# Order of the expert items in a mixture-of-experts layer: large ones right behind the fixed item, the other small ones last

### Which function is being tuned?

```python
logits = (h @ w_router + b_router)
top_l, top_e = lax.top_k(logits, MOE_TOPK)              # 2 of 8
gates = softmax(top_l)
# assignments sorted by expert; for the rows of each expert e:
out = (silu(x @ w1[e]) * (x @ w3[e])) @ w2[e]           # w1, w3: 1024 x 3584; w2: 3584 x 1024
y = segment_sum(out * gate, token)
```

### What does the change do?

Each engine loops over the large items first and over the small ones behind them, and the queue of loads follows the same order. Since the place of an item in the run (w) and its place among its kind (q for small, d for large) now differ, waits on things that only small items make count by q. What an item computes is as before.

```diff
@@ items
+            n_large = eng.value_load(n_items[0:1, 1:2], min_val=0, max_val=MAX_LARGE)
+            with eng.Fori(0, MAX_LARGE) as d:
+                with eng.If(n_large > d):
+                    large(d, d + 1)
+                eng.nop()
             n_small = eng.value_load(n_items[0:1, 0:1], min_val=0, max_val=MAX_SMALL)
             with eng.Fori(0, MAX_SMALL) as d:
                 with eng.If(n_small > d):
-                    small(d)
-                eng.nop()
-            n_large = eng.value_load(n_items[0:1, 1:2], min_val=0, max_val=MAX_LARGE)
-            with eng.Fori(0, MAX_LARGE) as d:
-                with eng.If(n_large > d):
-                    large(d, eng.value_load(n_items[0:1, 0:1], min_val=0, max_val=MAX_SMALL))
+                    small(d + 1, eng.value_load(n_items[0:1, 1:2], min_val=0, max_val=MAX_LARGE) + d + 1)
                 eng.nop()
@@ pe (act and dve alike)
-            def small(w, first=False):
+            def small(q, w, first=False):
                 for n in range(ES):
                     if n == 0:
-                        pe.wait_ge(ev("small_x_ready"), w + 1)
+                        pe.wait_ge(ev("small_x_ready"), q + 1)
...
-                        rows_small(w + 1, (b,))
+                        rows_small(q + 1, (b,))
...
-                        cols_small(w + 1)
+                        cols_small(q + 1)
...
-            last = items(pe, lambda: small(0, first=True), lambda d: small(d + 1),
-                         lambda d, n_small: large(d, n_small + d + 1))
+            last = items(pe, lambda: small(0, 0, first=True), small, large)
@@ sp
-            n_more = sp.value_load(n_items[0:1, 3:4], min_val=0, max_val=LIST)
-            with sp.Fori(0, LIST - 1) as i:
-                with sp.If(n_more > i):
-                    e = sp.value_load(expert_of[0:1, bass.ds(i, 1)], min_val=0, max_val=NE - 1)
-                    for s in range(ES):
-                        expert(e, i + 1, s)
-                sp.nop()
+            n_small = sp.value_load(n_items[0:1, 0:1], min_val=0, max_val=MAX_SMALL)
+            n_large = sp.value_load(n_items[0:1, 1:2], min_val=0, max_val=MAX_LARGE)
+            for count, most, ahead, at in ((n_large, MAX_LARGE, 0, n_small), (n_small, MAX_SMALL, n_large, 0)):
+                with sp.Fori(0, most) as d:
+                    with sp.If(count > d):
+                        e = sp.value_load(expert_of[0:1, bass.ds(at + d, 1)], min_val=0, max_val=NE - 1)
+                        for s in range(ES):
+                            expert(e, ahead + d + 1, s)
+                    sp.nop()
```

More of the change, by code:

```diff
@@ L1333, in small @@
                             if p == NCH - 1:
-                                keep_rows_small(w + 1)
+                                keep_rows_small(q + 1)
                             act.activation(g_cols[:, 0:256 * wide], t_b[:, 0, 0:256 * wide], ACT.Silu).then_inc(ev("moe_silu_ready"), 1)
                         if n == min(TURN_AT[p] + WBUF + 2, ES - 2):
-                            act.wait_ge(ev("moe_g_ready"), NCH * w + p + 1)
+                            act.wait_ge(ev("moe_g_ready"), NCH * q + p + 1)
                             g = g_buf[:, p % 2, 0:512 * wide].rearrange("p (t s n) -> p t s n", s=2, n=SMALL)
@@ L1340, in small @@
                                .then_inc(ev("moe_g_hi_ready"), 1)
-                keep_small(w + 1)
+                keep_small(q + 1)
             def large(d, w):
@@ L1363, in _ @@
             keep_small(0)
-            last = items(act, lambda: small(0, first=True), lambda d: small(d + 1),
-                         lambda d, n_small: large(d, n_small + d + 1))
+            last = items(act, lambda: small(0, 0, first=True), small, large)
             keep_out(last)
@@ L2015, in _, with select_small @@
             announce("moe_list_ready")
-            def select_small(w):
-                dve.wait_ge(ev("small_rows_filled"), 2 * w)
-                c = dve.value_load(column_of[0:1, bass.ds(w - 1, 1)], min_val=0, max_val=COLUMNS - 1)
+            def select_small(q):
+                dve.wait_ge(ev("small_rows_filled"), 2 * q)
+                c = dve.value_load(column_of[0:1, bass.ds(q - 1, 1)], min_val=0, max_val=COLUMNS - 1)
                 dve.tensor_copy(rank_c[:, :], rank_w[:, :, bass.ds(c, 1)].rearrange("p i o -> p (i o)")).then_inc(small_step, 1)
-                dve.wait_ge(small_step, 2 * w + 1)
+                dve.wait_ge(small_step, 2 * q + 1)
                 for i in range(3):
@@ L2025, in select_small, with large_column, select_large @@
                 last.then_inc(ev("small_sel_ready"), 1)
-            def select_large(d, w):
-                c = dve.value_load(column_of[0:1, bass.ds(w - 1, 1)], min_val=0, max_val=COLUMNS - 1)
+            def large_column(d):
+                return dve.value_load(column_of[0:1, bass.ds(first_large + d, 1)], min_val=0, max_val=COLUMNS - 1)
+            def select_large(d):
+                c = large_column(d)
                 dve.tensor_copy(rank_m[:, :], rank_w[:, :, bass.ds(c, 1)].rearrange("p i o -> p (i o)")).then_inc(ev("moe_large_step"), 1)
@@ L2064, in small @@
                             dve.wait_ge(ev("moe_gs_filled"), w)
-                            c = dve.value_load(column_of[0:1, bass.ds(w - 1, 1)], min_val=0, max_val=COLUMNS - 1)
+                            c = dve.value_load(column_of[0:1, bass.ds(q - 1, 1)], min_val=0, max_val=COLUMNS - 1)
                             dve.tensor_copy(gate_c[:, :], gate_w[:, :, bass.ds(c, 1)].rearrange("p i o -> p (i o)")).then_inc(small_step, 1)
-                            dve.wait_ge(small_step, 2 * w + 2)
+                            dve.wait_ge(small_step, 2 * q + 2)
                         gated(iota_twice, rank_c)
@@ L2072, in small @@
                         dve.wait_ge(ev("moe_gsel_ready"), w + 1)
-                        select_small(w + 1)
+                        select_small(q + 1)
                     for p, (j, wide) in enumerate(CHUNKS):
                         if n == min(TURN_AT[p] + WBUF + 1, ES - 2):
-                            dve.wait_ge(ev("moe_silu_ready"), NCH * w + p + 1)
+                            dve.wait_ge(ev("moe_silu_ready"), NCH * q + p + 1)
                             dve.wait_ge(ev("moe_gT_filled"), 2 * (NCH * w + p) + 2)
@@ L2102, in large @@
                         dve.wait_ge(ev("large_rows_filled"), 2 * d + 2)
-                        select_large(d + 1, w + 1)
+                        select_large(d + 1)
                     for p, (j, wide) in enumerate(CHUNKS):
@@ L2113, in large @@
                                               g_buf[:, p % 2, 0:512 * wide].bitcast(F32), ALU.subtract).then_inc(ev("moe_g_lo_ready"), 1)
-            select_large(0, dve.value_load(n_items[0:1, 0:1], min_val=0, max_val=MAX_SMALL) + 1)
-            last = items(dve, lambda: small(0, first=True), lambda d: small(d + 1),
-                         lambda d, n_small: large(d, n_small + d + 1))
+            first_large = dve.value_load(n_items[0:1, 0:1], min_val=0, max_val=MAX_SMALL)
+            select_large(0)
+            last = items(dve, lambda: small(0, 0, first=True), small, large)
             add_y(last, 0)
```

### Where does the old version spend its time?

The page is one execution under the profiler, slowest core; times in us unless marked ns, Lnnn a source line. Parts: engine busy times, 40 slices in busy tenths (PEclk is TensorE's granted clock), DMA queues, the critical chain, the costliest instruction groups (busy, mean ns, idle before and its releaser), DMA issues.

```text
span 1949.2 us, 26587 instructions
## 1 busy us (share of the span) xinstructions
PE 1807.9 (93%) x9702; PEld 1444.8 (74%) x9702; DVE 1506.6 (77%) x1568; ACT 1200.3 (62%) x1115; POOL 18.2 (1%) x73
## 2 busy tenths in 40 slices
PE   7898799999999789999999999999999999999997
PEld 4666479998887666777677677767777787787775
DVE  4777364555897589898998989899788787887884
ACT  2234154434456268787887878788666677676673
POOL 1000000000000000000000000000000000000000
PEclk8889799999899779999999999999999999999998
DMA  9587876555725169999999999999999899998970
GB/s 338 206 283 282 301 229 204 190 170 182 237 94 210 46 230 381 381 390 397 378 390 386 379 381 397 396 376 394 349 335 368 288 349 325 332 355 315 336 286 23
DMA packets 221527, 579.23 MB, mean 297 GB/s; under 512 B 10478, under 2 KB 73398, under 8 KB 221437
## 3 DMA queue, kind: packets, MB, share of 16 engines
q1 hardware_dynamic: 220429, 573.98, 80.7%
q0 software_dynamic: 1024, 4.25, 0.7%
HBM read 574.79 MB, written 4.35 MB: 297 GB/s over the span
## 4 chain that ended last, share of the span: by engine, by line
PE 67%; DVE 14%; issue 8%; ACT 7%; DMA 2%; DVEq 1%; SPq 0%; ACTq 0%; PEldq 0%
PE banks L961 19%; PE banks L491 14%; PE banks L949 13%; DVE w_lo L1894 9%; ACT w_hi L1273 4%; PE banks L772 3%; PE banks L919 3%; PE banks L792 2%; PE banks L905 1%; PE banks L865 1%; DMA ring<-in_ada_w_dram 1%; PE banks L883 1%; PE banks L547 1%; PE banks L567 1%; PE banks L530 1%
## 5 line engine op out<-in xcount | busy, mean ns | idle before, releaser
L1894 DVE TENSOR_TENSOR w_lo<-ring,w_hi 128x2048 fp32r<-128x2048 f32 x420 | 949.8, 2289 | 164.6 <-ACT w_hi L1273 164.6
L1273 ACT CAST w_hi<-ring 128x2048 fp32r<-128x2048 f32 x420 | 798.3, 1913 | 290.1 <-PE banks L961 175.5
L961 PE MATMUL banks<-w_hi,x_s 128*128 128x512 f32 x672 | 279.7, 416 | 43.1 <-DVE w_lo L1894 40.1
L949 PE MATMUL banks<-w_hi,g_buf 128*128 128x512 f32 x784 | 286.8, 406 | 9.7 <-DVE w_lo L1894 8.5
L961 PE MATMUL banks<-w_hi,x_m 128*128 128x512 f32 x896 | 288.6, 398 | 2.2 <-DVE w_lo L1894 2.2
L961 PE MATMUL banks<-w_lo,x_s 128*128 128x512 f32 x672 | 267.3, 398 | 0.0
L949 PE MATMUL banks<-w_lo,g_buf 128*128 128x512 f32 x560 | 221.2, 395 | 0.0
L1426 DVE TENSOR_TENSOR w_lo<-ring,w_hi 128x1024 fp32r<-128x1024 f32 x124 | 143.8, 1204 | 84.3 <-ACT w_hi L1094 83.5
L961 PEld LDWEIGHTS banks<-w_hi,x_s 128*128 128x128 f32 x672 | 127.2, 189 | 106.3 <-DVE w_lo L1894 76.5
L1094 ACT CAST w_hi<-ring 128x1024 fp32r<-128x1024 f32 x124 | 121.7, 1034 | 131.7 <-PE banks L491 59.0
L961 PEld LDWEIGHTS banks<-w_hi,x_m 128*128 128x128 f32 x896 | 168.3, 188 | 42.9 <-DVE w_lo L1894 2.7
(11 more groups left out here) (377 smaller groups left out, 2052.6 us busy)
## 6 DMA issues: line engine op xcount, KB each, us to landing
ring<-in_moe_w_dram SPq DMA_DIRECT2D x420, 1024.0 KB, 7.1
ring<-in_ada_w_dram SPq DMA_DIRECT2D x48, 1024.0 KB, 7.0
ring<-in_ffn_w_dram SPq DMA_DIRECT2D x30, 1024.0 KB, 5.4
ring<-in_attn_w_qkv_dram SPq DMA_DIRECT2D x12, 1024.0 KB, 10.2
ring<-in_conv_w_pw_dram SPq DMA_DIRECT2D x12, 1024.0 KB, 12.3
ring<-in_cache_k_dram SPq DMA_DIRECT2D x16, 512.0 KB, 7.8
ring<-in_cache_v_dram SPq DMA_DIRECT2D x16, 512.0 KB, 6.4
ring<-in_attn_w_o_dram SPq DMA_DIRECT2D x4, 1024.0 KB, 7.8
```

The costliest lines, as they stand in the source:

```text
L949: mm = pe.matmul(out_b[:, b, :], g, y, start=(p == 0 and t == 0 and i == 0), stop=(p == NCH - 1 and t == 2 * last + 1 and i == len(g_passe ...
L961: mm = pe.matmul(bk[:, b, :], x, y, start=(k == 0 and i == 0), stop=(k == KC - 1 and i == len(x_passes(k, hi, lo)) - 1), skip_group_check= ...
L1273: act.copy(w_unit(n)[0], ring[:, pos_of(n), :]).then_inc(ev("moe_hi_ready"), 1)
L1894: dve.tensor_tensor(lo, ring[:, pos_of(n), :], hi.bitcast(F32), ALU.subtract).then_inc(ev("moe_lo_ready"), 1)
```

### How long did it take before?

| what | value |
|---|---|
| time, median of 3 runs | 1951.68 us (1949.75 to 1955.5) |
| profiled execution | 1950.96 us, span 1949.2 us |
| PE busy | 1807.9 us (93%) |
| DVE busy | 1506.6 us (77%) |
| ACT busy | 1200.3 us (62%) |
| expert loads | 420 of 1024 KB, mean 297 GB/s over the whole span |
| passes of w_lo with x_s (small items), L961 | 672 matmuls |
| passes of w_lo with x_m (large items), L961 | 448 matmuls |

### What happened to the run time?

The kernel needs nearly the same time, 0.22% less.

| | before | after |
|---|---|---|
| time, median of 12 runs each | 1952.73 us | 1947.72 us |
| ratio, 95% interval | | 0.9978 (0.9969 to 0.9987) |
| profiled execution | 1950.96 us, span 1949.2 us | 1944.83 us, span 1943.1 us |
| first output copied (end of the fixed item) | 817.6 us | 814.9 us |
| last output copied | 1916.2 us | 1911.2 us |

The new order is faster: by the ratio it is 0.22%, 4.3 us (2.5 to 6.1), and the two medians lie 5.0 us apart. That is a third of the 13 us forecast. Of the 6.1 us between the two spans, 2.8 us lie ahead of the first output copy, where both kernels do the same work (over the eight profiles of this document that part took 814.9 to 823.5 us); the rest is 2.2 us between the copies and 1.1 us behind them.

What follows compares the result with a forecast made beforehand. The prediction took DMA to bound small items and PE large ones: 25 - 10 = 15 us of backlog saved, less about 2 us for skipped rounds and longer register sums, 1951.7 - 13 = 1938 us, range 1930 to 1949.

Steps and rivals of the forecast that it cites:

- the 13 us forecast: Whole kernel: the new order saves 15 us of backlog less about 2 us, 1951.7 - 13 = 1938 us.
- The first step of the prediction: Expert stage: DMA engines bound small items, at share 1.00 and 390 GB/s; PE bounds large items.
- the backlog: End of the old order: 25 us of PE work with idle DMA engines; large items in the middle let loading continue meanwhile.
- a rival that the chain of ACT, DVE and PE holds small items: Small items: not held by DMA, so the backlog is in both orders; time stays at 1951 us; chance of same 0.13.
- the 15 us that were to be saved: End of the expert stage: work behind the last landing falls from 25 to 10 us.
- The rival on the slow side: Change of kind: a full ring stops loads some 20 us; time about 1957 us; chance of slower 0.09.
- The loads end where they ended: End of loads: near 1890 us in both orders, as the same items hold the queue for the same time.
- The end of a small item, 10 us: Behind the last landing: only a small item's last units remain, with 8 matmuls, estimated at 10 us with the waits.
- Two us for skipped rounds and longer sums: Second loop: skipped rounds and longer register sums take about 2 us off the 15 us gain.
- the tail: Behind the last output copy: stays as it was.

### Why was the prediction wrong, point by point?

**Main cause.** The first step of the prediction took small items (experts with up to 64 rows) to be held by the DMA engines. They are held by a chain in which PE waits for the low part from DVE, DVE for the rounded part from ACT, and ACT for PE to be done with the unit three before. With the loads of all items but the first, fixed one cut to half, the new order took 1948.1 us against 1947.7 with whole loads, and a small item 113.9 us in either, so the loads don't hold it. With DVE's low parts cut to half, a small item fell to 108.1 us, so DVE is part of what does; that ACT and PE are the other links is read from the waits, and no run eased them alone. That PE holds the large items (up to 128 rows) fits, as it is busy 131.1 of 132 us in one. So there was next to nothing to save by the backlog, the loaded units that large items leave in the ring of seven 1 MB slots: the first small item behind them started with a full ring and took 113.4 us, 0.5 less than the others.

**What misled me.** The first step read a DMA share of 1.00 at 390 GB/s as a limit. Here that share went with nobody waiting for a load. With DVE's part halved, the loads really became the limit: share 1.03, but 407 GB/s, ACT waiting for loads by name, and 14.5 us from issue to landing. The page before had 7.1 us there, which at 2.7 us a load is fewer than three loads under way in a ring of seven. The waits of the kernel before in its small items (1000 to 1390 us) begin with these lines, and none behind them names a load:

```profile
PEld banks L961 <- DVE w_lo L1894: 45.1, 49, 2.7
DVE w_lo L1894 <- ACT w_hi L1273: 40.3, 45, 1.7
ACT w_hi L1273 <- PE banks L961: 36.6, 46, 1.7
ACT w_hi L1273 <- PE banks L949: 35.5, 22, 2.1
```

The Trainium skill, in "Perfetto Trace Analysis", section "Identifying the Most-Contended Engine", has DMA judged by the HBM utilization and not by occupancy, which its 16 engines make misleading. The runs agree on the occupancy: with the loads halved the rate fell to half, 194 GB/s, but the share only to 0.65. The rate alone would not have settled it here, since 387 GB/s is 95% of the 407 that the loads reached as the limit; the waits did.

**The side road that came true.** The prediction did name as a rival that the chain of ACT, DVE and PE holds small items, and put the time at 1951 us for it; its chance for no change was 0.13, so it gave this case hardly more. It was the main road. That the time still fell, and that 1947.7 us lies inside the range of 1930 to 1949, is luck: the 15 us that were to be saved did not come, and the gain of 4.3 us came from elsewhere (below). The rival on the slow side, a halt of the loads for some 20 us at the change of kind, did not come either: they went on at 266 GB/s there.

**The loads end where they ended.** This step held that the loads end at the same time in both orders. They did not: counted from the first output copy, they end at 1078.5 us in the new order and at 1073.4 in the old one. Even where the loads do hold the small items, with DVE's part halved, they end 11 us later in the new order, which leaves 4 of the 15 us between the first and the last output copy. The step forgot that the fixed item leaves a full ring too, which the old order spends in the small items behind it (104.2 us for the first, 108.0 for the next), as the new order spends that of the large items.

**The end of a small item, 10 us.** The prediction put 10 us from the last landing to the last output copy of a small item. With the loads as the limit (DVE's part halved) it was 10 us. In the kernel after it was 18, since units still waited in the ring there too.

**Two us for skipped rounds and longer sums.** The prediction took about 2 us off the gain for rounds that the second loop of an engine skips. The sign was wrong, as the skipped rounds cost the old order more: with none to skip, its two items at the change of kind took 1.6 us less, while the new order without them won 0.1 us between its output copies and 0.4 us behind the last one. (The sum of the prediction, 1951.7 - 13, is 1938.7; it was written as 1938.)

**Where the 4.3 us came from.** The two profiles show 3.3 us. Between the output copies it is 2.2 us, of which 1.5 are the skipped rounds: the gap between the orders falls from 2.2 to 0.7 us without them, and no run takes the 0.7 apart. In a small item PE has to wait for DVE, so a halt of ACT and DVE on the way out of it reaches PE, which idles 2.2 us at the first large unit and 0.6 without the rounds. On the way out of a large item PE still has prepared units ahead of it, and idles 0.76 us.

Behind the last copy, where the prediction let the tail stay as it was, it is 1.1 us. A higher clock of TensorE in the last normalization gives 1.5 us, and 0.4 us are lost again: PE goes on 1.44 us after the start of the last copy, against 1.07 in the old order, and in the new one too once the rounds are gone. The windows of the kernel before and after show the clock:

```profile
1916.00:1925.00 9.00, 4.26 (x17) 2.88 (x16) 3.37 (x8) 1.01 (x1) 0.00 (x0) 1.00 0.01 2
1925.00:1931.00 6.00, 5.51 (x16) 4.13 (x16) 3.61 (x16) 0.00 (x0) 0.00 (x0) 0.72 0.00 0
```

```profile
1911.00:1920.00 9.00, 4.26 (x17) 2.88 (x16) 3.00 (x6) 1.01 (x1) 0.00 (x0) 1.00 0.01 2
1920.00:1925.00 5.00, 4.03 (x16) 2.38 (x16) 4.10 (x17) 0.00 (x0) 0.00 (x0) 1.00 0.00 0
```

The same 16 matmuls took 5.51 us at a mean granted clock of 0.72 behind the large item, part of them at the lower level of 1.2 GHz, and 4.03 us at 1.00 behind the small one. Without skipped rounds they again took 5.6 us in the old order and 4.0 in the new. Why the clock fell in one order and not in the other stays open (last section). What remains up to 4.3 us is less than the interval resolves.

### What carries over to other kernels?

A DMA share of 1.00 did not mean here that the loads were the limit. Ask whether anyone waits for a load by name, and divide the time from issue to landing by the time per load: the ring of seven with fewer than three loads under way was waiting for its consumers. Three engines that wait for each other through a few buffers can hold a stage though none of them is busy all the time (PE 105, DVE 103 and ACT 91 of 114 us here), and the time of equal items then repeats to a few hundredths of a microsecond (113.87 to 113.94). Reordering stages can only gain from a backlog that the next stage really lacks, so look at what the next stage already starts with in the old order.

### What did the runs show of the hardware?

- One core's loads of 1 MB from one queue reached 407 GB/s over a whole item (108.1 us for 42 of them), and at that rate the DMA share reads 1.03; at 387 GB/s it reads 1.00. The Trainium skill, "Perfetto Trace Analysis", section "Roofline", puts a core that streams alone at up to about 120% of a share of 358 GB/s; 407 is 114% of that share and so within it, which agrees.
- Three rounds of a loop whose body is skipped cost 1.6 us at the change from small to large items, where PE had no prepared units ahead; at the change from large to small, where it had, four such rounds cost 0.1 us.
- The granted clock of TensorE in the last normalization differed between kernels, in one profile of each. Its 16 matmuls took 5.5 to 5.6 us, with a mean clock of 0.72 to 0.76 in the windows around them, in all three profiles that end on a large item and in the new order with DVE's low parts cut to half. They took 4.0 us at 1.00 in the other four profiles that end on a small item. What decides it is not shown. Where a large item was last, PE had no idle gap before it (from 1860 us to the item's end in the kernel before), and in three of the four with the clock at 1.00 it had short waits, the last of 0.97 us some 2 us before its end; with DVE's low parts cut to half the last wait lay 20 us before its end. But with these low parts and the loads halved together PE had no gap for the last 66 us of the item (1788 to 1854), and the clock stayed at 1.00.
